# Expert weights in units of 512 rows by 1024 columns, all six split, with the next expert's gate units around the down units

**Profiler page.** One profiled execution on the slowest core, in us unless ns is written; L12 is line 12 of the kernel. 1 busy time (PEld: TensorE's weight loads), 2 busy tenths in 40 slices (PEclk: granted clock), 3 DMA queues, 4 the chain that ended last, 5 costly groups with the idle time before them and its releaser, 6 DMA issues.

```text
span 1471.8 us, 17544 instructions
## 1 busy us (share of the span) xinstructions
PE 1404.0 (95%) x6207; PEld 928.3 (63%) x6207; DVE 1152.3 (78%) x1306; ACT 814.0 (55%) x749; POOL 157.8 (11%) x203
## 2 busy tenths in 40 slices
PE   6999993999999999999999999999999999999994
PEld 4887452666666666666666666666666666666662
DVE  5756145788888888888888888888888888888886
ACT  4133130656565556666666666666665665565554
POOL 2900003000000000000000000000000000000000
PEclk8899985999999999999999999999999999999997
DMA  8003732799999999999999999999999999999995
GB/s 258 1 1 121 280 118 75 278 359 357 358 357 356 359 363 361 356 356 357 356 357 358 356 357 355 358 356 356 356 358 355 357 357 359 357 358 356 357 356 181
DMA packets 219952, 455.69 MB, mean 310 GB/s; under 512 B 6061, under 2 KB 7754, under 8 KB 219930
## 3 DMA queue, kind: packets, MB, share of 16 engines
q1 hardware_dynamic: 208922, 423.19, 79.7%
q0 software_dynamic: 7520, 26.35, 7.4%
q10 hardware_dynamic: 3488, 5.85, 1.3%
HBM read 436.11 MB, written 19.27 MB: 309 GB/s over the span
## 4 chain that ended last, share of the span: by engine, by line
PE 93%; DMA 3%; DVE 2%; ACT 1%; issue 0%; SPq 0%; POOLq 0%; POOL 0%; DVEq 0%
PE bank L1203 20%; PE bank L1198 20%; PE bank L1197 20%; PE bank L1187 15%; PE bank L1102 4%; PE bank L976 3%; PE bank L1175 3%; PE bank L1003 3%; PE bank L996 2%; DMA ring<-in_w_in 1%; DMA wout<-in_w_out 1%; PE bank L1042 1%; DMA hx<-sums 0%; PE bank L1050 0%; PE bank L1041 0%
## 5 line engine op out<-in xcount | busy, mean ns | idle before, releaser
L781 DVE TENSOR_TENSOR ring_low<-ring,high_of 128x2048 fp32r<-128x2048 f32 x322 | 724.7, 2282 | 150.6 <-ACT high_of L570 150.5
L570 ACT ACTIVATE high_of<-ring 128x2048 fp32r<-128x2048 f32 x324 | 602.3, 1907 | 152.2 <-PE bank L1198 150.5
L1197 PE MATMUL bank<-high_of,x_split 128*96 128x512 f32 x1024 | 427.4, 417 | 0.0
L1198 PE MATMUL bank<-high_of,x_split 128*96 128x512 f32 x1024 | 403.9, 394 | 0.0
L1203 PE MATMUL bank<-ring_low,x_split 128*96 128x512 f32 x1024 | 279.5, 395 | 0.0
L1187 PE MATMUL bank<-ring,rows 128*96 128x512 f32 x512 | 225.0, 592 | 0.0
L1198 PEld LDWEIGHTS bank<-high_of,x_split 128*96 128x96 f32 x1024 | 166.2, 162 | 70.9
L1203 PEld LDWEIGHTS bank<-ring_low,x_split 128*96 128x96 f32 x1024 | 165.6, 162 | 71.0
L1197 PEld LDWEIGHTS bank<-high_of,x_split 128*96 128x96 f32 x1024 | 165.9, 162 | 69.6
L627 ACT ACTIVATE y_both<-bank,gate_c 96x512 f32<-96x512 f32 x64 | 43.9, 685 | 265.8 <-PE bank L1187 198.8
L1187 PEld LDWEIGHTS bank<-ring,rows 128*96 128x96 f32 x512 | 83.5, 163 | 120.9 <-issue 119.3
(11 more groups left out here) (196 smaller groups left out, 1215.6 us busy)
## 6 DMA issues: line engine op xcount, KB each, us to landing
ring<-in_w_gate SPq DMA_DIRECT2D x65, 2048.0 KB, 15.8
ring<-in_w_up SPq DMA_DIRECT2D x65, 2048.0 KB, 16.3
ring<-in_w_down SPq DMA_DIRECT2D x64, 2048.0 KB, 14.7
ring<-in_w_in SPq DMA_DIRECT2D x2, 2048.0 KB, 17.8
wout<-in_w_out SPq DMA_DIRECT2D x2, 2048.0 KB, 11.8
hx<-in_x SPq DMA_DIRECT2D x4, 512.0 KB, 3.9
sums<-hx ACTq DMA_DIRECT2D x1, 2048.0 KB, 8.4
normed_rows<-work ACTq DMA_DIRECT2D x1, 2048.0 KB, 12.0
```

Source lines behind the costliest of these rows:

```text
L570: s.activation(half_unit(high_of[buffer], p), half_unit(ring[u], p), ACT.Copy).then_inc(high_set, 1)
L781: v.tensor_tensor(half_unit(ring_low[u], p), half_unit(ring[u], p), half_unit(high_of[buffer], p), ALU.subtract).then_inc(low_set, 1)
L1197: mm(dst, high[:, k, :], wh[:, k, :], start=False, stop=False)
L1198: i = mm(dst, low[:, k, :], wh[:, k, :], start=False, stop=False)
```

**Timings so far.**

- measured, median of 3: 1471.85 us
- profiled execution (its span): 1471.8 us
- TensorE busy: 1404.0 us, 95%
- VectorE busy: 1152.3 us, 78%
- ScalarE busy: 814.0 us, 55%
- high parts on ScalarE (L570): 324, mean 1907 ns
- low parts on VectorE (L781): 322, mean 2282 ns
- plain float32 products (L1187): 512 records, mean 592 ns
- chain that ended last: TensorE 93%, DMA 3%, VectorE 2%, ScalarE 1%

**Task.**

```python
def expert_block(args):
    toks, e = args
    xb = h_pad[toks]
    gate = jnp.minimum(xb @ w_gate[e] + b_gate[e], SWIGLU_LIMIT)
    up = jnp.clip(xb @ w_up[e] + b_up[e], -SWIGLU_LIMIT, SWIGLU_LIMIT)
    glu = gate * jax.nn.sigmoid(SWIGLU_ALPHA * gate)
    return ((up + 1.0) * glu) @ w_down[e] + b_down[e]
```

**Modification.** The units become 512 rows by 1024 columns, so that one unit feeds both halves of an output, in two banks. All six are split, with three buffers for high parts. Per expert the order becomes up 0, up 1, gate 0 of the next expert, down 0, down 1, gate 1 of the next expert; the gate units of the first expert are computed ahead of the loop. ScalarE makes the gated value out of the gate's bank with one function (Gelu_apprx_sigmoid), and VectorE caps it afterwards, at the value the function has at the limit. The high parts of x and of the activation are copied by ScalarE out of the bank, the low parts taken by VectorE out of the bank; norm_ffn_g is multiplied into the stored rows ahead of the loop. The two early splits before the loop are gone.

```diff
 BODIES = NE // UNROLL
-SPLIT = 5
 UNITS = 6
+GATE_0, GATE_1, UP_0, UP_1, DOWN_0, DOWN_1 = range(UNITS)
+KU = KC // 2
 COLS = 512
+PER_ROUND = UNITS * NE + 2
+HIGHS = 3
 AHEAD = 2
 NEP = NE + AHEAD
 FIRST_SUMS = 32
...
             return ap.unsqueeze(2).to_broadcast([ap.shape[0], ap.shape[1], n])
-        weight = [a["w_gate"], a["w_up"], a["w_gate"], a["w_up"], a["w_down"], a["w_down"]]
-        which_half = [0, 0, 1, 1, 0, 1]
+        weight = [a["w_gate"], a["w_gate"], a["w_up"], a["w_up"], a["w_down"], a["w_down"]]
+        ring_of = [0, 4, 1, 2, 5, 3]
         def unit_src(at, u):
-            c = which_half[u] * COLS
+            k = (u % 2) * KU
             whole = weight[u][0].rearrange("e d n -> (e d n)")
-            return whole[bass.ds(at, D * D)].rearrange("(k p n) -> p k n", p=P, n=D)[:, :, c:c + COLS]
+            return whole[bass.ds(at, D * D)].rearrange("(k p n) -> p k n", p=P, n=D)[:, k:k + KU, :]
+        def unit_tile(u):
+            return ring[ring_of[u]][:].rearrange("p (k n) -> p k n", k=KU)
         def half_unit(ap, p):
             return ap[:, p * (KC // 2) * COLS:(p + 1) * (KC // 2) * COLS]
+        def turn(r, e, pos):
+            return r * PER_ROUND + e * UNITS + (2 + pos)
         block = ctx.enter_context(nc.Block())
...
             sp.wait_ge(rounds_set, 1)
             rounds = sp.value_load(rounds_i[0:1, 0:1], min_val=1, max_val=ROUNDS)
             with sp.Fori(0, rounds) as r:
-                with sp.Fori(0, NE - 1) as e:
+                for u in (GATE_0, GATE_1):
+                    sp.wait_ge(unit_done, r * PER_ROUND + (u + 1))
+                    load(D * D, u)
+                with sp.Fori(0, NE - 2) as e:
+                    for pos, (u, ahead) in enumerate(((UP_0, 1), (UP_1, 1), (GATE_0, 2), (DOWN_0, 1), (DOWN_1, 1),
+                                                      (GATE_1, 2))):
+                        sp.wait_ge(unit_done, turn(r, e, pos) + 1)
+                        load_at(e + ahead, u)
+                for pos, u in enumerate((UP_0, UP_1, GATE_0, DOWN_0, DOWN_1, GATE_1)):
+                    sp.wait_ge(unit_done, turn(r, NE - 2, pos) + 1)
+                    load(0 if u in (GATE_0, GATE_1) else (NE - 1) * D * D, u)
+                with sp.If(r + 1 < rounds):
+                    sp.wait_ge(unit_done, (r + 1) * PER_ROUND)
                     for u in range(UNITS):
-                        load(e + 1, u, r * NE + e)
-                for u in range(2):
-                    freed(u, r * NE + (NE - 1))
-                    load(0, u)
-                with sp.If(r + 1 < rounds):
-                    for u in range(2, UNITS):
-                        freed(u, r * NE + (NE - 1))
                         load(0, u)
...
-            def high_part(u, A, buffer, first=False):
+            def high_part(u, S, landed, buffer, used=None):
+                act.wait_ge(weights_in[u], landed * 16)
                 for p in range(2):
-                    if p == 0:
-                        act.wait_ge(weights_in[u], A * 16 + 16)
-                        act.wait_ge(high_used, A * SPLIT + (u + 1))
-                        if not first:
-                            act.wait_ge(low_set, A * (2 * SPLIT) + (2 * u - 2))
-                    s.activation(half_unit(high_of[buffer], p), half_unit(ring[u], p), ACT.Copy
+                    act.wait_ge(high_used, S * 2 + (p + 1) if used is None else used)
+                    s.activation(half_unit(high_of[buffer], p), half_unit(ring[ring_of[u]], p), ACT.Copy
                                  ).then_inc(high_set, 1)
...
-                if t == NT - 1:
-                    act.wait_ge(mixed, NT)
-                    s.activation(den[:], den[:], ACT.Copy).then_inc(high_used, 2)
-                    high_part(0, 0, 0, True)
...
-            act.wait_ge(xn_set, 9)
+            act.wait_ge(h_rows_set, NT)
             act.dma_start(normed_rows.rearrange("(t p) d -> p t d", p=P), normed[:, :, :]).then_inc(normed_stored, 16)
-            high_part(1, 0, 1, True)
             act.wait_ge(top_set, 1)
             s.activation(top_e[:], top_e[:], ACT.Exp).then_inc(top_exp, 1)
-            s.activation(sink_e[:], sink_e[:], ACT.Copy).then_inc(y_scaled, 1)
+            s.activation(sink_e[:], sink_e[:], ACT.Copy).then_inc(y_scaled, 2)
+            s.activation(den[:], den[:], ACT.Copy).then_inc(high_used, 2 * HIGHS)
+            act.wait_ge(sums_set, 16)
             act.wait_ge(rounds_set, 1)
             rounds = act.value_load(rounds_i[0:1, 0:1], min_val=1, max_val=ROUNDS)
+            def x_high_out(n, q):
+                for h in range(2):
+                    act.wait_ge(x_T, n + (h + 1))
+                    s.activation(x_parts[q][0][:, 4 * h:4 * h + 4, :],
+                                 bank[7 - h][:, 0:4 * CAP].rearrange("p (k n) -> p k n", k=4), ACT.Copy
+                                 ).then_inc(xh_set, 1)
             with act.Fori(0, rounds) as r:
+                high_part(GATE_0, None, r * (NE + 1) + 1, 1, r * (2 * PER_ROUND) + 2 * HIGHS)
+                high_part(GATE_1, None, r * (NE + 1) + 1, 2, r * (2 * PER_ROUND) + 2 * HIGHS)
+                x_high_out(r * (2 * (NE + 1)), 0)
                 with act.Fori(0, BODIES) as b:
+                    s.activation(spare_act[:], iota_cap[:, 0:1], ACT.Gelu_apprx_sigmoid)
                     for j in range(UNROLL):
                         A = r * NE + b * UNROLL + j
-                        def sigmoid(h):
-                            act.wait_ge(gate_capped, A * 2 + (h + 1))
-                            s.activation(glu_t[:, h * COLS:(h + 1) * COLS], gate_t[:, h * COLS:(h + 1) * COLS],
-                                         ACT.Sigmoid, scale=ALPHA).then_inc(sigmoids, 1)
-                        def actT_out(h):
+                        G = r * (NE + 1) + b * UNROLL + (j + 2)
+                        T = r * PER_ROUND + b * (UNITS * UNROLL) + (UNITS * j + 2)
+                        def act_high_out(h):
                             act.wait_ge(act_T, A * 2 + (h + 1))
-                            for dst in (actT, act_high):
-                                i = s.activation(dst[:, 4 * h:4 * h + 4, :],
-                                                 bank[6 + h][:, 0:4 * CAP].rearrange("p (k n) -> p k n", k=4), ACT.Copy)
-                            i.then_inc(actT_set, 1)
-                        high_part(2, A, j % 2)
-                        sigmoid(0)
-                        high_part(3, A, (j + 1) % 2)
-                        high_part(4, A, j % 2)
-                        actT_out(0)
-                        sigmoid(1)
-                        high_part(0, A + 1, (j + 1) % 2)
-                        actT_out(1)
-                        for i, h in enumerate((1, 0)):
-                            act.wait_ge(down_ready, A * 2 + (i + 1))
-                            if i == 0:
-                                act.wait_ge(sums_landed, A * 16 + FIRST_SUMS - 16)
+                            s.activation(act_high[:, 4 * h:4 * h + 4, :],
+                                         bank[6 + h][:, 0:4 * CAP].rearrange("p (k n) -> p k n", k=4), ACT.Copy
+                                         ).then_inc(act_high_set, 1)
+                        high_part(UP_0, T, A + 1, 0)
+                        act.wait_ge(unit_done, T)
+                        for h in range(2):
+                            s.activation(glu_t[:, h * COLS:(h + 1) * COLS], bank[h][0:CAP, :], ACT.Gelu_apprx_sigmoid
+                                         ).then_inc(glu_set, 1)
+                        x_high_out((r * (NE + 1) + b * UNROLL + (j + 1)) * 2, (j + 1) % 2)
+                        high_part(UP_1, T + 1, A + 1, 1)
+                        high_part(GATE_0, T + 2, G, 2)
+                        high_part(DOWN_0, T + 3, A + 1, 0)
+                        act_high_out(0)
+                        high_part(DOWN_1, T + 4, A + 1, 1)
+                        act_high_out(1)
+                        high_part(GATE_1, T + 5, G, 2)
+                        act.wait_ge(unit_done, T + 5)
+                        act.wait_ge(sums_landed, A * 16 + FIRST_SUMS - 16)
+                        for h in range(2):
                             s.activation(y_rows[j % 2][:, h * COLS:(h + 1) * COLS], bank[4 + h][0:CAP, :], ACT.Copy,
                                          scale=gate_c[0:CAP, j:j + 1]).then_inc(y_scaled, 1)
-                        high_part(1, A + 1, j % 2)
+            act.wait_ge(unit_done, rounds * PER_ROUND)
...
             pool_windows(NG - 2)
             pool_windows(NG - 1)
-            def low_part(u, A, buffer, pieces=(0, 1)):
+            def low_part(u, S, buffer, pieces=(0, 1)):
                 for p in pieces:
-                    dve.wait_ge(high_set, A * (2 * SPLIT) + (2 * u + p + 1))
-                    v.tensor_tensor(half_unit(ring_low[u], p), half_unit(ring[u], p), half_unit(high_of[buffer], p),
+                    dve.wait_ge(high_set, S * 2 + (p + 1))
...
```

(234 more changed lines are left out.)

19 lines of the change are left out of this document (8 added, 11 removed).

**After the run.** New time over old: 1.0533, so slower.

The changed kernel took 1550.38 us (median of 4 runs, 1549.31 to 1551.78) beside 1472.3 us for the kernel before: a ratio of 1.0533 (95% interval 1.0518 to 1.0548), slower by 78 us. The forecast was 1443 us.

What follows compares the result with a forecast made beforehand. TensorE was taken to bound the expert loop. From 1471.85 us, 38 off for the split half, 6 added for extra work, 2 off before the loop and 5 added for waits gave 1443 us, range 1432 to 1457.

Steps and rivals of the forecast that it cites:

- the list of what TensorE would wait for: In the expert loop: the activation must follow the last up unit within some 3 us; TensorE waits 0.1 to 0.3 us per expert.
- The way to the slower side: Expert loop: VectorE and ScalarE ring not closing in 36.2 us, period 37.6 us, kernel about 1480 us; slower overall given 0.07.
- The gain from splitting the last unit: Down block of each expert: float32 half turned into a split one gives back about 1.2 us of TensorE time, 38 us in all.
- VectorE was forecast at 33 us of 36.2: Expert loop: two more low parts at 2.3 us each, less some other work, make VectorE over 90% busy, against 85% before.
- transfers are not the limit: Expert loop: six units of 2.1 MB and the gathers need about 34 us per expert, at 358 GB/s on average.
- The stage ahead of the loop: Before the loop: loses the early split of two units, gains a weighted norm and one more load, about -2 us.
- The 5 us of waits: Expert loop: TensorE waits of 0.1 to 0.3 us per expert, 5 us in all.
- 5.6 were priced: Last expert: the first gate unit for an expert that does not exist stands before its down units, +5.6 us.

**Why the prediction was wrong.**

**The main cause of the loss.** The new order places the next expert's gate bias right behind the up units. TensorE comes to it 5.9 us after the products that search an expert's tokens (the find), where it stood 25.9 us after them before. GpSimd writes that bias row behind the gather, which cannot start before VectorE has the tokens' places; and in the new order VectorE starts a low part (the subtraction of a unit's high part from the unit) at that moment, which stretches GpSimd's three instructions from 1.6 to 5.8 us. With VectorE held still until the row was written, the gather's instruction took 946 ns instead of 2821 and the row was in time. The Trainium skill, GPSIMD Engine Reference, section "Key points", says that GpSimd shares its SBUF interfaces with VectorE and contends with VectorE instructions that have two SBUF inputs. The trace agrees: the low part is such an instruction.

TensorE stands 2.33 to 3.16 us in every expert and is given half the clock (1.2 GHz) afterwards in 23 of 32. With the bias row written ahead of the gather, and nothing else changed, the kernel took 1428.88 us instead of 1550.38; with the pause filled by spare products, 1515.95 us. So of 121.5 us the clock is 34 and the late row itself 87. The Trainium skill, TensorE: Matmul & The Clock Gate, section "What's actually happening", says that the clock is set by how busy the engine has been recently; here too the rows agree, eight products at 3.76 us behind a pause and none slow once the pause was filled.

**The step that failed** is the list of what TensorE would wait for. The prediction followed VectorE and ScalarE through the new order and priced their lateness at 0.1 to 0.3 us per expert, 5 us in all. It left out the third engine, GpSimd, which was busy for only 32 of 400 us in the loop, and so put the wait for the bias row at nothing, without asking when each operand of the moved gate unit is written. In the kernel before that row was ready at 834.3 for a use at 850.4; in the changed kernel it is ready at 828.05, and TensorE could have used it at 825.8. In place of the 0.1 to 0.3 us the runs showed 3.9 us per expert (40.02 against 36.14 us), 124 us over 32 experts. The duration of GpSimd's instructions, too, could not be carried over from the old trace, as they were stretched in the new one.

**The way to the slower side** that it named, the in-order chain of VectorE and ScalarE not closing in 36.2 us, at 1480 us, was not what happened. With the bias row early TensorE is busy for 400 of 400 us while VectorE does 357 and ScalarE 288. The chain is tight all the same: holding VectorE back by 1.8 us per expert, in the kernel that left GpSimd's order as it was, gave a period 1.2 us longer than that (37.35 us; 1467.82 us in all).

**What held.** The gain from splitting the last unit was right, and shows once the bias row is early: the down block went from 12.9 us without its transposes (13.2 with them) to 11.5 us; 1.3 us were measured on the period (37.45 to 36.14) where 1.2 were forecast; the prediction's own figures, 13.2 less 0.3 less 11.6 us, give 1.3. VectorE was forecast at 33 us of 36.2, over 90% busy, and does 357 of 400 us, 89%, without being the limit. That transfers are not the limit held too (370 GB/s on average, and TensorE waits for none in the loop).

**Terms mis-sized**, found when the pause is out of the way: such a kernel, 1428.9 us, is still 14 us below the forecast of 1443, and below its range of 1432 to 1457. The stage ahead of the loop was priced at -2 us. The first bias product of the experts stands at 239.50 in the changed kernel and at 248.98 in the kernel before: -9.5 us. The rows show where most of it comes from. In the kernel before:

```profile
220.73 8.97 POOL L443 TENSOR_TENSOR ring_low<-ring,high_of 128x2048 fp32r<-128x2048 f32 x2 [145.74 <-DVE ring_low L781]
...
221.37 3.88 DVE L823 TENSOR_TENSOR top_e<-top 128x16 f32<-128x16 f32 x1
...
225.38 4.87 DVE L832 TENSOR_TENSOR work<-iota_exp,top_f 128x512 f32<-128x512 f32 x1
```

The same two VectorE instructions of the changed kernel:

```profile
220.66 0.18 DVE L833 TENSOR_TENSOR top_e<-top 128x16 f32<-128x16 f32 x1
...
220.96 0.69 DVE L842 TENSOR_TENSOR work<-iota_exp,top_f 128x512 f32<-128x512 f32 x1
```

GpSimd's early low part had held up VectorE's routing for 7.9 us, as VectorE's low parts now hold up GpSimd. No run tried this part alone; the rows fit it. So the stage ahead gives 7.5 us more than was forecast. The 5 us of waits that were forecast for the loop did not come with the row early, and the gain per expert, 1.31 us instead of 1.2, gives 4 us over 32 experts. On the other side, the way from the first bias product to the first find in the loop, which now also holds the second gate unit computed ahead of the loop, grew from 13.8 to 21.1 us, 7.3 where 5.6 were priced. Together this is about 15 us, near the 14 measured.

**What to carry to other kernels.**

When a unit of work is moved earlier, list every operand of its first instruction and look up in the old trace when each is written, the smallest ones and those of a nearly idle engine too. Take the duration of a GpSimd instruction from a stretch in which VectorE does what it will do beside it. A short pause of TensorE may cost more than its length: here filling one that stayed gained 34.4 us, and removing it gained 121.5.

**What the runs showed of the hardware.**

- VectorE's subtraction with both inputs in SBUF stretches GpSimd's instructions beside it: a 1 x 1 addition from 0.18 to 2.17 us, the issue of a gather from 0.95 to 2.82 us. With VectorE held still both were short again. Beside a low part on GpSimd, VectorE's 128 x 16 subtraction took 3.88 us, and 0.18 without; no run tried this alone.
- TensorE pauses of 2.33 to 2.37 us were followed by products at half the clock in 16 of 25 cases, pauses of 3.13 to 3.16 us in 7 of 7 (granted 0.97 on average in the loop); with the pause filled, and with pauses of 0.8 to 1.64 us only, the loop ran at 1.00.
- Rows of 4 KB instead of 2 KB halved the packets (208922 to 109738 on the weights' queue). With the period at 36.14 us the transfers ran at 370 GB/s without TensorE waiting for one.
